# A causal depthwise convolution laid out by time phases, all 31 taps on TensorE, with the layer norm in that layout

### What is the reference?

```python
h = rms_norm(x, norm_g)                          # x: (4, 4096, 2048)
z = h @ w_in                                     # w_in: 2048 x 7168
a_val, a_glu, a_gate, q, k, v, b_gate = jnp.split(z, SPLIT_POINTS, axis=-1)   # 1024 columns each

u = a_val * jax.nn.sigmoid(a_glu)
u = causal_depthwise_conv(u, conv_w, conv_b)     # 31 taps over time, each channel by itself
u = jax.nn.silu(layer_norm(u, conv_norm_g, conv_norm_b))   # over the 1024 channels
u = u @ conv_pw_w + conv_pw_b                    # pointwise projection, 1024 x 1024
y_a = u * jax.nn.silu(a_gate)

q = rms_norm(q per head, q_norm_g)               # 16 heads of 64
o = dilated_attention_mixture(q, k, v)           # windows (128,1), (512,4), (2048,16)
y_b = o * jax.nn.silu(b_gate)
return x + jnp.concatenate([y_a, y_b], axis=-1) @ w_out
```

### Which lines change?

Time is split by its remainder modulo 4. A chunk's `u` (bf16) is written by VectorE with its four phases apart, stored to DRAM, and read back in four parts, so that the 128 partitions hold 4 phases x 32 channels of one group instead of 128 channels; a chunk gives four such groups of 256 steps. In that form all 31 taps of a group are nine matmuls of 128x128 weights with 256 columns each, the weights (32x32 diagonals, 144 of them in a chunk) made by one VectorE multiply. The 12 taps on VectorE, the 19 diagonals on ScalarE and the scaled copies of `u` go. The sums of the layer norm run chunk by chunk between projections, with 256 columns; mean, variance and rstd are 256 wide; VectorE and ScalarE normalise in the phase layout, and the linear part of the swish moves to ScalarE, four instructions of 256 a chunk. The swish is stored to DRAM and read back with channels on partitions (`swT`) for the pointwise projection. Two of the eight gate projections run ahead of the end of the sums; the gates take up to three PSUM pairs instead of four. The pointwise projection now stands in the query function, and the first two query projections follow it whole, ahead of the first query norm.

```diff
-            e.tensor_copy(out=htail[:].rearrange("p c (r j) -> p c r j", j=2),
-                          in_=hTA[:].rearrange("p c (r j) -> p c r j", j=64)[:, :, :, 62:64]).then_inc(*htail_made.tick())
+
+            for q in range(4):
+                m = e.tensor_copy(out=htail[:, :, 8 * q:8 * q + 8].rearrange("p c (j s) -> p c j s", s=4),
+                                  in_=hTA[:].rearrange("p c (s q j) -> p q c j s", q=4, j=64)[:, q, :, 62:64])
+            m.then_inc(*htail_made.tick())
...
+        def conv(c):
             key = ("cv", blk, c)
-            for s in P.take(key, 10 + c % 2):
+            for s in P.take(key, 10):
                 e.wait_ge(*s)
-            e.wait_ge(*ubf_made.at(blk, c))
-            e.wait_ge(*wd_made.at(blk, c))
-            for half in range(2):
-                for n_ in range(NPE):
-                    k = 31 - NPE + n_
-                    m = e.matmul(pair(key)[:, half * 512:half * 512 + 512], lhsT=cvb["wd"][c % 2][:, n_, :],
-                                 rhs=cvb["ubf"][c % 2][:, 2 + k + half * 512:2 + k + half * 512 + 512],
-                                 start=(n_ == 0), stop=(n_ == NPE - 1))
+            e.wait_ge(*u_in[c % 2].at(blk, c))
+            e.wait_ge(*wt_made.at(blk, c))
+            wt = cvb["wt"][c % 2][:].rearrange("k (x p) c -> k x (p c)", p=4)
+            for g in range(4):
+                for d in range(9):
+                    m = e.matmul(pair(key)[:, 256 * g:256 * g + 256], lhsT=wt[:, 9 * g + d, :],
+                                 rhs=cvb["us"][c % 2][:, g, 8 - d:264 - d], start=(d == 0), stop=(d == 8))
             m.then_inc(*P.filled(key))
-        for u, kind in ((8, "S"), (9, "Q")):
-            for s in P.take((kind, blk), u):
-                e.wait_ge(*s)
-        for c in range(8):
-            for kind, tile, ok in (("S", "ybf", ybf_made), ("Q", "ysq", ysq_made)):
+
+        def stats(c):
+
+            for kind, tile, ok, b in (("S", "ybf", ybf_made, 6), ("Q", "ysq", ysq_made, 7)):
+                if c == 0:
+                    for s in P.take((kind, blk), b):
+                        e.wait_ge(*s)
                 e.wait_ge(*ok.at(blk, c))
-                for half in range(2):
-                    m = e.matmul(pair((kind, blk))[:, half * 512:half * 512 + 512], lhsT=onesf[:],
-                                 rhs=lnb[tile][c % 2][:, half * 512:half * 512 + 512], start=(c == 0), stop=(c == 7))
+                for g in range(4):
+                    m = e.matmul(bank(b)[:, 0:256], lhsT=onesq[:], rhs=cvb[tile][c % 2][:, g, :],
+                                 start=(c == 0 and g == 0), stop=(c == 7 and g == 3))
                 if c == 7:
                     m.then_inc(*P.filled((kind, blk)))
             if c < 7:
                 m.then_inc(*stat_added.tick(blk, c))
...
+        def gate(c):
             wb, w_ok, n = weight("conv", blk, "gate", c // 4)
             e.wait_ge(*w_ok)
             key = ("gate", blk, c)
-            for s in P.take(key, 8 + (c + 2) % 4):
+            for s in P.take(key, 8 + c % 2 if c < 4 else 8 + c % 3):
                 e.wait_ge(*s)
             for half in range(2):
...
+        if blk == 2:
+            e.wait_ge(*htail_made.at())
+            halo(0)
+        else:
+            e.wait_ge(*h_in.at())
+        for c in range(8):
+            if blk == 2 and c == 4:
+                halo(1)
+            proj(c)
+            if c:
+                conv(c - 1)
+            if c >= 2:
+                stats(c - 2)
+        gate(0)
+        conv(7)
+        stats(6)
+        gate(1)
+        stats(7)
+        for c in range(2, 8):
+            gate(c)
+
+    def pw_pe(e, blk):
         wb, w_ok, n = weight("conv", blk, "pw")
         e.wait_ge(*w_ok)
-        e.wait_ge(*swish_made.at(blk, 7))
+        e.wait_ge(*sw_in.at(blk, 7))
         for co in range(8):
             key = ("pw", blk, co)
...
-            for s in P.take(key, 8 + (co + 2) % 4):
+            for s in P.take(key, 10 + co % 2):
                 e.wait_ge(*s)
             for half in range(2):
                 for ci in range(8):
                     m = e.matmul(pair(key)[:, half * 512:half * 512 + 512], lhsT=wb[:, ci, co * 128:(co + 1) * 128],
-                                 rhs=mixT[:, 8 + ci, half * 512:half * 512 + 512], start=(ci == 0), stop=(ci == 7))
+                                 rhs=lnb["swT"][:, ci, half * 512:half * 512 + 512], start=(ci == 0), stop=(ci == 7))
...
+
+        def squares(c):
+            e.wait_ge(*P.done(("cv", blk, c)))
+            if c >= 2:
+                e.wait_ge(*stat_added.at(blk, c - 2))
+            e.copy(out=cvb["ybf"][c % 2][:], in_=y[:, 4 * c:4 * c + 4, :]).then_inc(*ybf_made.tick(blk, c))
+            e.activation(out=cvb["ysq"][c % 2][:], in_=y[:, 4 * c:4 * c + 4, :], func=AF.Square).then_inc(*ysq_made.tick(blk, c))
+
...
-            e.activation(out=cvb["hv"][i][:].rearrange("p (j r) -> p j r", r=16), in_=in_time(pair(("val", blk, c))[:]),
-                         func=AF.Copy, scale=0.5).then_inc(*P.freed(("val", blk, c)))
-            if c >= 2:
-                e.wait_ge(*P.full(("cv", blk, c - 2)))
-            for n_ in range(NPE):
-                k = 31 - NPE + n_
-                m = e.activation(out=cvb["wd"][i][:, n_, :], in_=ident[:], func=AF.Copy, scale=convw[:, c, k:k + 1])
-            m.then_inc(*wd_made.tick(blk, c))
-            e.wait_ge(*u_made.at(blk, c))
-            e.copy(out=cvb["ubf"][i][:], in_=cvb["u"][i][:]).then_inc(*ubf_made.tick(blk, c))
...
+            e.activation(out=cvb["th"][:], in_=pair(("glu", blk, c))[:], func=AF.Tanh,
+                         scale=0.5).then_inc(*P.freed(("glu", blk, c)))
+            if c:
+                squares(c - 1)
+        squares(7)
...
+        def gate(c):
             e.wait_ge(*P.full(("gate", blk, c)))
             if c:
                 e.wait_ge(*P.done(("gate", blk, c - 1)))
             e.activation(out=lnb["gth"][:], in_=pair(("gate", blk, c))[:], func=AF.Tanh, scale=0.5).then_inc(*gth_made.tick(blk, c))
+
+        e.wait_ge(*P.full(("S", blk)))
+        e.wait_ge(*P.full(("Q", blk)))
+        gate(0)
+        e.wait_ge(*P.done(("Q", blk)))
+        e.activation(out=lnb["rstd"][:], in_=lnb["tmp"][:], func=AF.Ln, bias=LN_EPS).then_inc(*rstd_ln.tick(blk))
+        e.wait_ge(*rstd_ln.now())
+        e.activation(out=lnb["rstd"][:], in_=lnb["rstd"][:], func=AF.Exp, scale=-0.5).then_inc(*rstd_made.tick(blk))
+        for c in range(8):
+            i = c % 2
             if c >= 2:
                 e.wait_ge(*swish_made.at(blk, c - 2))
             e.wait_ge(*y_scaled.at(blk, c))
-            e.activation(out=lnb["th2"][i][:], in_=y[:, c, :], func=AF.Tanh, scale=vec05[:, 0, c:c + 1],
-                         bias=vec05[:, 1, c:c + 1]).then_inc(*th2_made.tick(blk, c))
+            for g in range(4):
+                n = 4 * c + g
+                m = e.activation(out=lnb["th2"][i][:, g, :], in_=y[:, n, :], func=AF.Tanh, scale=vec05[:, 0, n:n + 1],
+                                 bias=vec05[:, 1, n:n + 1])
+            m.then_inc(*th2_made.tick(blk, c))
+            for g in range(4):
+                n = 4 * c + g
+                m = e.activation(out=lnb["vp"][i][:, g, :], in_=y[:, n, :], func=AF.Identity, scale=vec025[:, 0, n:n + 1],
+                                 bias=vec025[:, 1, n:n + 1])
+            m.then_inc(*vp_made.tick(blk, c))
+            if c + 1 < 8:
+                gate(c + 1)
...
-        def merge(c):
+        def tap_weights(c):
+            if c >= 2:
+                e.wait_ge(*P.full(("cv", blk, c - 2)))
+            e.tensor_tensor(out=cvb["wt"][c % 2][:], in0=identq[:].unsqueeze(1).to_broadcast([128, 144, 32]),
+                            in1=taps[:, c, :].unsqueeze(2).to_broadcast([128, 144, 32]), op=ALU.mult).then_inc(*wt_made.tick(blk, c))
+
+        def taken(c):
             e.wait_ge(*P.full(("cv", blk, c)))
-            e.tensor_tensor(out=y[:, c, :], in0=pair(("cv", blk, c))[:], in1=y[:, c, :],
+            e.tensor_tensor(out=y[:, 4 * c:4 * c + 4, :], in0=pair(("cv", blk, c))[:].rearrange("p (g j) -> p g j", g=4),
+                            in1=vecq[:, 0, 4 * c:4 * c + 4].unsqueeze(2).to_broadcast([128, 4, 256]),
                             op=ALU.add).then_inc(*P.freed(("cv", blk, c)))
 
+        if blk == 2:
+            e.wait_ge(*taps_made.at())
+        tap_weights(0)
+        tap_weights(1)
         for c in range(8):
-            i = c % 2
-            u, yc, aa = cvb["u"][i], y[:, c, :], cvb["accA"]
+            ub = cvb["ubf"][c % 2]
...
-            e.tensor_copy(out=u[:, 0:32], in_=u_tail[:, c, :])
+                e.wait_ge(*u_made.at(2, c))
+            e.tensor_copy(out=ub[:, :, 0:8], in_=u_tail[:, c])
+            e.wait_ge(*P.done(("glu", blk, c)))
+            for q in range(4):
+                m = e.scalar_tensor_tensor(out=ub[:, q, 8:264].rearrange("p (j s) -> p j s", s=4), in0=of_phase(cvb["th"][:], q),
```

(172 more changed lines are left out.)

72 lines of the change are left out of this document (16 added, 56 removed).

### What does the profiler show before the change?

The page is one execution under the profiler, slowest core; times in us unless marked ns, Lnnn a source line. Parts: engine busy times, 40 slices in busy tenths (PEclk is TensorE's granted clock), DMA queues, the critical chain, the costliest instruction groups (busy, mean ns, idle before and its releaser), DMA issues.

```text
span 1973.0 us, 28132 instructions; the slowest of 8 cores (1942.3 to 1973.0 us)
## 1 busy us (share of the span) xinstructions
PE 1704.2 (86%) x10880; PEld 830.6 (42%) x10880; DVE 844.1 (43%) x919; ACT 708.5 (36%) x1024; POOL 39.0 (2%) x38
## 2 busy tenths in 40 slices
PE   1799999999989798998876789679989998878698
PEld 1354444444444343443544434234433444545343
DVE  1244323230137675821554521148875513555312
ACT  2357244350333336314654500033335125655100
POOL 0000000000000000000000000000000000000000
PEclk9899999999999899999988989889999999989899
DMA  9986354500911505394566588913151663685486
GB/s 196 176 193 145 70 124 125 159 34 5 174 42 14 72 2 84 43 181 72 109 114 140 99 198 196 192 43 58 29 85 18 113 130 49 126 151 117 81 192 176
DMA packets 213202, 213.59 MB, mean 108 GB/s; under 512 B 111056, under 2 KB 176720, under 8 KB 208464
## 3 DMA queue, kind: packets, MB, share of 16 engines
q1 hardware_dynamic: 144944, 140.48, 30.0%
q0 software_dynamic: 68128, 71.31, 24.1%
HBM read 244.77 MB, written 38.14 MB: 143 GB/s over the span
## 4 chain that ended last, share of the span: by engine, by line
PE 56%; DMA 11%; DVE 10%; ACT 9%; issue 8%; SPq 5%; another core or an unknown queue 1%; DVEq 0%; ACTq 0%
PE PP L558 12%; PE PP L417 11%; PE PP L430 9%; DMA xr<-xe 7%; PE PP L596 5%; PE PP L803 4%; PE PP L634 3%; PE PP L932 3%; PE PP L916 3%; PE PP L1094 2%; ACT pt L964 2%; DMA vt<-v_s 2%; PE PP L897 2%; SPq L1141 2%; PE PP L386 2%
## 5 line engine op out<-in xcount | busy, mean ns | idle before, releaser
L1094 PE MATMUL PP<-wbuf,mixT 128*128 128x512 bf16 x1024 | 231.2, 389 | 38.9 <-DVE mixT L1014 23.8
L558 PE MATMUL PP<-hT,wbuf 128*128 128x512 bf16 x1024 | 229.9, 386 | 27.0 <-DVE ot L1114 22.6
L964 ACT ACTIVATE pt<-PP 128x1024 bf16<-128x1024 f32 x192 | 186.4, 1024 | 142.2 <-PE PP L897 142.2
L991 DVE TENSOR_TENSOR pt<-pt,masks 128x1024 bf16<-128x1024 bf16 x192 | 130.6, 691 | 154.5 <-ACT pt L964 154.5
L916 PE MATMUL PP<-pt,vt 128*128 128x128 bf16 (+2 forms) x1728 | 115.1, 222 | 71.4 <-DVE acc L999 32.7
L1094 PEld LDWEIGHTS PP<-wbuf,mixT 128*128 128x128 bf16 x1024 | 101.1, 100 | 168.4 <-issue 56.2
L558 PEld LDWEIGHTS PP<-hT,wbuf 128*128 128x128 bf16 x1024 | 101.4, 99 | 152.8 <-issue 36.8
L657 ACT ACTIVATE th<-PP 128x1024 f32<-128x1024 f32 x16 | 16.4, 1025 | 370.6 <-PE PP L558 370.6
L932 PE MATMUL PP<-hT,wbuf 128*128 128x512 bf16 x512 | 137.9, 405 | 0.0
L596 PE MATMUL PP<-ubf,wd 128*128 128x512 bf16 x608 | 134.1, 378 | 1.3 <-ACT ubf L668 1.3
L1114 DVE TENSOR_TENSOR ot<-PP,xr 128x512 f32<-128x512 f32 x64 | 44.1, 691 | 205.5 <-DMA xr<-xe 184.0
(11 more groups left out here) (102 smaller groups left out, 1854.3 us busy)
## 6 DMA issues: line engine op xcount, KB each, us to landing
wbuf<-w_in POOLq DMA_DIRECT2D x23, 2048.0 KB, 20.3
xt<-xe SPq DMA_DIRECT2D x64, 512.0 KB, 6.8
wbuf<-w_out POOLq DMA_DIRECT2D x8, 2048.0 KB, 17.5
xr<-xe SPq DMA_DIRECT2D x128, 128.0 KB, 3.8
out<-ot SPq DMA_DIRECT2D x128, 128.0 KB, 2.5
kTw<-kT_s SPq DMA_DIRECT2D x16, 768.0 KB, 5.6
v_s<-vnat SPq DMA_DIRECT2D x8, 1056.0 KB, 11.8
vt<-v_s SPq DMA_DIRECT2D x16, 528.0 KB, 6.1
```

Of the source, the lines that this page charges most:

```text
L558: m = e.matmul(pair(key)[:, half * 512:half * 512 + 512], lhsT=wb[:, ck, (c % 4) * 128:(c % 4) * 128 + 128], rhs=hTA[:, ck, half * 512:hal ...
L964: e.activation(out=atb["pt"][(2 * k + h) % 6][:], in_=pair(key)[:], func=AF.Exp, scale=0.125).then_inc(*P.freed(key))
L991: e.tensor_tensor(out=p[:], in0=p[:], in1=masks[:, (2 + c, 1, 0)[pat], :], op=ALU.mult).then_inc(*mask_made.tick(blk, k, h))
L1094: m = e.matmul(bank(b), lhsT=mixT[:, c, tt * 128:(tt + 1) * 128], rhs=wb[:, c, :], start=(c == 0), stop=(c == 15))
```

### How long did it take before?

| | before |
|---|---|
| time, median of 3 runs | 1974.97 us (lowest 1971.96) |
| the profiled execution | 1974.57 us, span 1973.0 us (slowest core) |
| spans of the eight cores | 1942.3 to 1973.0 us |
| TensorE busy with matmuls | 1704.2 us (86%) |
| VectorE busy | 844.1 us (43%) |
| ScalarE busy | 708.5 us (36%) |
| mean granted TensorE clock, slowest core | 0.952 of full speed |
| chain that ended last, by engine | PE 56%, DMA 11%, DVE 10%, ACT 9% |

### Did it help?

Slower: a run takes 1.5% more time than it did.

The changed kernel took 2003.51 us (median of 4 runs, 1997.02 to 2015.29), beside 1975.57 us for the kernel before. The ratio is 1.0154, with a 95% interval of 1.0089 to 1.0220: slower by about 30 us, clear of the measurement's noise; the interval reaches just past 2%. Some runs fall into a slower state, mostly with the cores of one die at a lower clock: the ratios leave such runs out, the medians given do not. The profiled execution took 2007.61 us, its slowest core spans 2006.0 us, and the mean granted TensorE clock of the cores is 0.927 to 0.936, where it was 0.952 to 0.959.

The account below looks back on a forecast made before the run. TensorE was taken to set the pace up to each block's last projection; 44 us from cheaper taps plus 4 us from queries gave 48 us, less some clock, with no gain behind the loop: 1929 us, range 1903 to 1956.

Parts of the forecast that it names:

- the 48 of my sum: Whole kernel: 44 us saved in the chunk loops of two blocks plus 4 us in the queries, less some clock.
- The chunk loop: Up to a block's last GLU projection: six chunks of taps fall from 50 to about 28 us, saving 22 us a block.
- The wait for the second GLU weights: In the chunk loop: weights come 20.3 us after their slot is free, leaving waits of some 7 us (block 2) and 2 us (block 3).
- I see no gain: From the last GLU projection to the pointwise one: about 95 us, against 96 us in the old kernel.
- Taps, sums and two gates: First term of the stretch behind the last GLU projection: about 24 us.
- the trip of `u`: Storing and reloading `u` through DRAM: some 10 us, fitting behind a projection, judged by 2.5 us for a small store.
- The chain of eight chunks of normalisation and swish: Behind the loop, VectorE and ScalarE work in series: about 7.3 us a chunk, 59 us in all.
- The queries: Stretch from the pointwise projection to the first scores: a gain of perhaps 2 us a block.
- The way to the other side: Slower case: normalisation chain and its DRAM trips take 11 us a chunk, each block loses 30 us, time ends at 1990 us.
- some clock: Whole kernel: an unsized deduction from the 48 us gain, for lower clock after idle stretches.

### Why was the prediction wrong?

**The main cause.** The kernel became slower by about 30 us because the new layout sends data through DRAM at moments when weight loads of 2 MB occupy the DMA engines. With those loads held back until the trips were done, and nothing else changed, the kernel took 0.9914 of the time of the kernel before (0.9880 to 0.9948; median 1962.2 us, with one run of 2005.8 in it), where the changed kernel stands at 1.0154 (1.0089 to 1.0220). The difference of the ratios, 0.024 of some 1972 us, is 47 us, more than the whole loss. The stretch between the last GLU projection and the pointwise projection went from 127.4 and 121.5 us to 103.0 and 103.2. From the store of the last `u` to the taps that read it (723.71 to 746.75) the profile puts the busy share of the DMA engines at 1.05 (it counts a packet where it starts), which is all of it; with the loads held back it is 0.33 in that place (722.74 to 729.18). Whether the trips lose their time in the DMA engines alone or also in the memory behind them, no run separates.

Even so the kernel was faster by only some 17 us, and not by the 48 of my sum. Against the kernel before, the loop over the chunks then gave 23.0 and 18.2 us in the two blocks, but the stretch behind it still cost 7.1 and 7.3, and the queries 6.0 and 5.2.

**The chunk loop: right, with some luck in block 2.** I forecast 22 us saved in each block, from taps of 3.9 us a chunk instead of 8.4. Measured: 4.11 us a chunk, and 22.5 and 19.2 us a block. From one chunk to the next TensorE takes 18.63 us (687.10 to 705.73) where it took 22.04 (706.09 to 728.13): 20 us for six chunks. The wait for the second GLU weights that I expected in block 2, some 7 us, came as 6.5 us (2.6 to 6.8 on the eight cores); the 2 us that I expected in block 3 did not come. But at that place of block 2 the old kernel had already stood 11.4 us for VectorE, which I had not counted, having taken VectorE's taps to fit beside TensorE's work everywhere. First the kernel before, then the changed one:

```profile
658.64 3.54 PE L573 MATMUL PP<-htail,wbuf 128*128 128x32 bf16 x128 [11.44 <-DVE y L703]
```

```profile
647.12 1.87 PE L589 MATMUL PP<-htail,wbuf 128*128 128x32 bf16 x64 [6.51 <-DMA wbuf<-w_in]
```

**"I see no gain" behind the loop: the step that failed.** I put the stretch from the last GLU projection to the pointwise projection at 95 us, equal to the 96 before; it took 127.4 and 121.5. I sized its two trips through DRAM as if nothing else were on the DMA engines. Its terms on the slowest core in block 2 (41 + 68 + 22 = 131 us):

- Taps, sums and two gates, forecast 24 us, took 41. I let the trip of `u`, 10 us, hide behind a projection of 14 us. That holds for seven chunks; the eighth has only a gate in front of it, and its trip took 23 us, so TensorE waited 15.3 us.
- For rstd ahead of the chain and the trip of the last swish behind it my sum leaves 12 us (95 less 24 and 59); they took 3.9 and 18.1. The only size that I had for a store was a median of the kernel before (2.5 us, for half the bytes and in another stage). With the weight loads held back the trip of the swish took 7.6 us and the trip of `u` 6.5: my sizes would have been near or ample without the loads beside them.
- The chain of eight chunks of normalisation and swish, forecast 59 us, took 68. A ScalarE instruction of 256 elements takes 0.52 us, not the 0.4 that I estimated from 0.30 for 128 elements; a chunk takes 8.0 us, not 7.3 (and the terms that I named, 3 x 1.23 and 8 x 0.4 us, add up to 6.9). One chunk took 4 us more, behind a gate that had waited for its PSUM until 792.89. With eight instructions merged into two the stretch fell by 10.7 and 10.0 us.

I had both numbers before me: that a weight load takes some 20 us, and that a slot is refilled when its last reader is done. The last reader of a slot is the last projection or the last gate, so that the loads set out at 720.26 and 823.88 and the last `u` and the last two chunks of the swish at 723.71, 825.18 and 836.48, beside them. I used the loads only as something TensorE waits for, and not as traffic.

The same 256 KB store landed in 2.1 us alone and in 9.3 and 10.0 us beside a weight load from another queue. The Trainium skill, in "DMA: Bandwidth & Descriptors", section "Queues, rings and completion order", says that each DMA engine takes turns, packet by packet, between the queues that have work for it. The trace agrees in that the two share the engines; in what turns they do, no run here shows.

**The queries: wrong in sign.** I forecast a gain of 2 us a block from two projections ahead of the first norm; they took 5.3 and 6.3 us longer. The third projection needs the PSUM pair of the first, which is free only behind the first norm, and that norm now stands 3.5 us later. With the old order alone put back, the query stretch was 68.9 us again in block 3, as before the change, and 69.3 in block 2 on the four cores whose clock was not lowered there.

**The way to the other side.** I named a slower case, 1990 us, by a normalisation chain of 11 us a chunk. The stretch did lose 31.5 and 25.6 us, but the chain took 8.0 us a chunk; the trips beside weight loads made most of it (24.4 and 18.3 us came back with the loads held). That the case named nearly the right time is luck.

**The clock fell with the waits.** The same stretch before the change and after it: its length, busy time of TensorE's matmuls, its weight loads, VectorE, ScalarE and GpSimd, the granted clock, the DMA share and GB/s.

```profile
742.00:838.00 96.00, 82.81 (x366) 34.34 (x365) 65.80 (x60) 45.88 (x58) 3.23 (x3) 0.98 0.43 62
```

```profile
719.70:851.20 131.50, 71.67 (x354) 35.63 (x351) 43.84 (x42) 48.48 (x81) 3.16 (x3) 0.80 0.59 99
```

TensorE is busy 71.7 of 131.5 us, at a granted clock of 0.80; before the change it was busy 82.8 of 96 us at 0.98. The granted clock fell to 0.50, the lower of its two levels (1.2 of 2.4 GHz), four times in this stretch, each time while TensorE stood idle. After the wait of 15.3 us the 36 tap matmuls took 5.62 instead of 4.11 us, and two later rows of gates 8.46 instead of 7.07 and 30.14 us, where half of the old row of eight gates is 27.7: an estimate of 5 us a block, from these rows. I had allowed for this only as "some clock".

### What carries over to other kernels?

When a change adds a trip through DRAM, put the times of all other transfers beside it, and ask what starts at the moment the last trip sets out: the load into a weight slot starts when the slot's last reader ends, which is often just then. A trip hides behind what runs in front of it, so count it for the last chunk, where the least work is left. A load that is needed much later can wait for the small transfer that is needed now.

### What did the runs show of the hardware?

- On the slowest core a store of 256 or 264 KB took 2.0 to 2.4 us with no weight load of that core on its way (two took 3.3 and 4.6), and 6.2 to 9.9 us with one of 2 MB beside it for over four fifths of its time; the reloads of `u`, 66 KB each, landed after 3.1 us in the median and after 13.3 at worst.
- Four ScalarE instructions of 256 elements took 2.08 us, one of 1024 elements 1.24 us, each with scale and bias by partition: cutting it into four costs 0.84 us.
- Holding weight loads back moved the contention instead of removing it: the attention's first value loads took 20 to 27 us instead of 4 to 9, and there the stretches show no time lost.
